# Five of eight multiplies by rstd go to GpSimd, and the norm's weights into the copy out of PSUM

**Profiler page.** One profiled execution on the slowest core, in us unless ns is written; L12 is line 12 of the kernel. 1 busy time (PEld: TensorE's weight loads), 2 busy tenths in 40 slices (PEclk: granted clock), 3 DMA queues, 4 the chain that ended last, 5 costly groups with the idle time before them and its releaser, 6 DMA issues.

```text
span 1794.6 us, 22200 instructions
## 1 busy us (share of the span) xinstructions
PE 1703.4 (95%) x8042; PEld 1375.9 (77%) x8042; DVE 880.5 (49%) x1414; ACT 707.8 (39%) x1183; POOL 141.8 (8%) x203
## 2 busy tenths in 40 slices
PE   8999988999999999999978999999998899999996
PEld 6666767888878888778866788888886688888885
DVE  3343255777773334666664544444226644444223
ACT  4543154444442223666664433223224522233221
POOL 1000000000000020355530000000002000000000
PEclk9999789999999999999999999999998899999998
DMA  4111012232323353112102132233321123322331
GB/s 168 59 36 48 24 59 80 93 97 97 102 82 106 94 126 112 48 48 62 46 24 94 63 101 93 93 97 102 94 94 47 36 94 96 103 93 94 98 102 47
DMA packets 56004, 145.90 MB, mean 81 GB/s; under 512 B 14032, under 2 KB 18800, under 8 KB 55680
## 3 DMA queue, kind: packets, MB, share of 16 engines
q1 hardware_dynamic: 54528, 141.58, 24.9%
q0 software_dynamic: 688, 2.31, 0.6%
q10 hardware_dynamic: 720, 1.10, 0.2%
HBM read 139.72 MB, written 2.10 MB: 79 GB/s over the span
## 4 chain that ended last, share of the span: by engine, by line
PE 87%; DVE 5%; ACT 4%; POOL 2%; issue 1%; DMA 0%; ACTq 0%; DVEq 0%
PE ps L1551 25%; PE ps L1552 25%; PE ps L1553 25%; POOL wlo L605 1%; DVE x L1199 1%; PE ps L1879 1%; PE ps L1917 1%; DVE hlo L1182 1%; PE ps L1677 1%; ACT whi L632 1%; ACT hhi L739 1%; PE ps L1784 1%; PE ps L1864 1%; DVE mt L1193 1%; PE ps L1865 1%
## 5 line engine op out<-in xcount | busy, mean ns | idle before, releaser
L1551 PE MATMUL ps<-hhi,whi 128*128 128x512 f32 x1520 | 616.0, 405 | 40.6 <-DVE hlo L1182 23.1
L1552 PE MATMUL ps<-hlo,whi 128*128 128x512 f32 x1520 | 597.5, 393 | 0.0
L1553 PE MATMUL ps<-hhi,wlo 128*128 128x512 f32 x1520 | 597.4, 393 | 0.0
L1036 DVE TENSOR_TENSOR wlo<-raw,whi 128x1024 fp32r<-128x1024 f32 x245 | 300.3, 1226 | 554.9 <-ACT whi L632 552.4
L632 ACT ACTIVATE whi<-raw 128x1024 fp32r<-128x1024 f32 x258 | 273.0, 1058 | 595.4 <-PE ps L1553 595.1
L1551 PEld LDWEIGHTS ps<-hhi,whi 128*128 128x128 f32 x1520 | 288.5, 190 | 122.4 <-issue 35.8
L1552 PEld LDWEIGHTS ps<-hlo,whi 128*128 128x128 f32 x1520 | 288.7, 190 | 62.1 <-issue 6.4
L1553 PEld LDWEIGHTS ps<-hhi,wlo 128*128 128x128 f32 x1520 | 288.6, 190 | 61.1
L1551 PE MATMUL ps<-ahi,whi 128*128 128x512 f32 x528 | 205.5, 389 | 1.9 <-DVE wlo L1036 1.9
L1553 PE MATMUL ps<-ahi,wlo 128*128 128x512 f32 x528 | 205.4, 389 | 0.0
L1552 PE MATMUL ps<-alo,whi 128*128 128x512 f32 x528 | 205.4, 389 | 0.0
(11 more groups left out here) (285 smaller groups left out, 1625.6 us busy)
## 6 DMA issues: line engine op xcount, KB each, us to landing
raw<-w_up_b SPq DMA_DIRECT2D x88, 512.0 KB, 3.4
raw<-w_up_a SPq DMA_DIRECT2D x44, 512.0 KB, 3.5
raw<-w_in_b SPq DMA_DIRECT2D x23, 512.0 KB, 3.5
raw<-w_in_a SPq DMA_DIRECT2D x19, 512.0 KB, 3.5
raw<-w_down_b SPq DMA_DIRECT2D x16, 512.0 KB, 3.4
raw<-w_out_a SPq DMA_DIRECT2D x8, 512.0 KB, 3.5
raw<-w_down_a SPq DMA_DIRECT2D x8, 512.0 KB, 3.4
raw<-w_out_b SPq DMA_DIRECT2D x8, 512.0 KB, 3.5
```

What stands on the lines that cost most here:

```text
L1036: dve.tensor_tensor(wlo[n % SPL][:, :], raw[n % RAW][:, :], whi[n % SPL][:, :].bitcast(f32), ALU.subtract).then_inc(lo_done, 1)
L1551: pe_.matmul(out, wh, hi, start=start, stop=False)
L1552: pe_.matmul(out, wh, lo, start=False, stop=False)
L1553: return pe_.matmul(out, wl, hi, start=False, stop=stop)
```

**Starting point.**

| | before |
|---|---|
| median of 3 runs (lowest to highest) | 1799.23 us (1797.2 to 1800.12) |
| profiled execution, its time / its span | 1796.35 us / 1794.6 us |
| TensorE matmul busy | 1703.4 us (95%) |
| VectorE busy | 880.5 us (49%) |
| ScalarE busy | 707.8 us (39%) |
| GpSimd busy | 141.8 us (8%) |
| idle of TensorE ahead of L1551's matmuls (hhi), most of it until VectorE's hlo | 40.6 us, of it 23.1 us |
| VectorE's multiply of post (L1193), its add (L1199), 32 each: median | 745 ns, 685 ns |

**Reference program.**

```python
def rmsnorm(x, g):
    xf = x.astype(jnp.float32)
    y = xf * lax.rsqrt(jnp.mean(xf * xf, axis=-1, keepdims=True) + RMS_EPS)
    return (y * g.astype(jnp.float32)).astype(x.dtype)

def second_block(x, norm_g, ...):
    h = x
    for layer in range(DEPTH_2):
        g = norm_g[layer]
        u = rmsnorm(h, g[0])
        m = mixer_fox_nsa(u, ...) if layer % 2 == 0 else mixer_pool(u, ...)   # mixer_pool ends in "y * scale"
        h = h + rmsnorm(m, g[1])
        u = rmsnorm(h, g[2])
        h = h + rmsnorm(swiglu(u, ...), g[3])
    return h
```

**Change tried.** GpSimd multiplies the tiles 1, 3, 5, 6 and 7 of each branch by `rstd`; VectorE keeps 0, 2 and 4, and all adds and low halves. The weights of the norm are now the scale of ScalarE's copy from PSUM to `mt`; for the pooling layer, whose copy has a scale of its own, VectorE forms the product of both once, at the start. The scale of the squares stays as it was. On GpSimd the multiplies of the second branch come ahead of the construction of `band` in program order.

```diff
+POST_POOL = [1, 3, 5, 6, 7]
...
+            def post(e):                                  # GpSimd
+                pool.wait_ge(rstd_ready, e + 1)
+                for m in POST_POOL:
+                    pool.tensor_tensor(tile(mt, m), tile(mt, m), rstd[:, :], ALU.mult).then_inc(post_pool, 1)
+
+            for e in (3, 5):
+                if ("post", e) in flow:
+                    post(e)
             if "pool" in names:
...
+            for e in (7, 9):
+                if ("post", e) in flow:
+                    post(e)
...
                 if p not in XMODE:                        # ScalarE
-                    act.activation(tile(mt, m), ps[:, bank, :], ACT.Copy, scale=scale).then_inc(evac[p], 1)
+                    gain = "pool_gain" if p == "pool" else GAIN[next(e for e in POSTS if STREAMED[e] == p)]
+                    act.activation(tile(mt, m), ps[:, bank, :], ACT.Copy, scale=col(gain, m)).then_inc(evac[p], 1)
...
                 if e == 0:                                # VectorE
                     dve.wait_ge(ld_gain, 16)
+                    dve.tensor_tensor(vec[:, NVEC:NVEC + KD], vec[:, VEC["pool_scale"]:VEC["pool_scale"] + KD],
+                                      vec[:, VEC["g11"]:VEC["g11"] + KD], ALU.mult).then_inc(gain_done, 1)
...
             def post(e):                                  # VectorE
                 dve.wait_ge(rstd_ready, e + 1)
-                base = 8 * POSTS.index(e)
+                base = (KD - len(POST_POOL)) * POSTS.index(e)
                 split = e + 1 in APPLIED
                 for m in range(KD + 1):
-                    if m < KD:
-                        dve.scalar_tensor_tensor(out=tile(mt, m), in0=tile(mt, m), scalar=col(GAIN[e], m),
-                                                 in1=rstd[:, :], op0=ALU.mult, op1=ALU.mult).then_inc(post_done, 1)
+                    if m < KD and m not in POST_POOL:
+                        dve.tensor_tensor(tile(mt, m), tile(mt, m), rstd[:, :], ALU.mult).then_inc(post_done, 1)
                     if m >= 1 and split:
                         lower(e + 1, 8 * APPLIED.index(e + 1), m - 1)
                     if m < KD:
-                        dve.wait_ge(post_done, base + m + 1)
+                        if m in POST_POOL:
+                            dve.wait_ge(post_pool, len(POST_POOL) * POSTS.index(e) + POST_POOL.index(m) + 1)
+                        else:
+                            dve.wait_ge(post_done, base + sum(i not in POST_POOL for i in range(m + 1)))
                         dve.tensor_tensor(tile(x, m), tile(x, m), tile(mt, m), ALU.add).then_inc(x_done, 1)
```

More of the change, by code:

```diff
@@ L130, in build @@
         ones = sb("ones", [P, P])
-        vec = sb("vec", [P, NVEC])
+        vec = sb("vec", [P, NVEC + KD])
         convw = sb("convw", [P, 4 * 2 * KF])
-        epsc = sb("epsc", [P, 32])
+        epsc = sb("epsc", [P, 32 - KD])
         invc = sb("invc", [P, MAXW])
@@ L248, in build @@
         h_hi, h_lo = sem("h_hi"), sem("h_lo")
-        post_done, x_done = sem("post_done"), sem("x_done")
+        gain_done, post_done, post_pool, x_done = sem("gain_done"), sem("post_done"), sem("post_pool"), sem("x_done")
         ld_x, ld_gain, ld_vec, ld_cmp = [sem(f"ld_x{m}") for m in range(KD)], sem("ld_gain"), sem("ld_vec"), sem("ld_cmp")
@@ L300, in col @@
         def col(name, t=0):
-            return vec[:, VEC[name] + t:VEC[name] + t + 1]
+            c = (NVEC if name == "pool_gain" else VEC[name]) + t
+            return vec[:, c:c + 1]
         def peel_of(p):
@@ L987, in pool_layer @@
                 p = "pool"
+                act.wait_ge(gain_done, 1)
                 act.wait_ge(B["rt"], 1)
@@ L1006, in pool_layer @@
                         split_hi(FIRST[p] + 3, 0)
-            act.dma_start(vec[:, :], vecs).then_inc(ld_gain, 16)
+            act.dma_start(vec[:, 0:NVEC], vecs).then_inc(ld_gain, 16)
             for m in range(0, KD, 2):
```

**Forecast.** It took a ring of ScalarE's high halves and VectorE's adds and low halves to bound the first three branches; 12 us lost there plus 2.3 us in the last made 14 us, hence 1813 us, between 1804 and 1819 in 8 of 10.

**Effect.** Change in run time: +0.79%.

| | before | after |
|---|---|---|
| median of 5 runs (lowest to highest) | 1797.2 us (1794.73 to 1800.12) | 1812.65 us (1809.75 to 1816.86) |
| ratio, 95% interval | | 1.0079 (1.006 to 1.0099) |
| span of the profiled execution | 1794.6 us | 1809.6 us |

What follows compares the result with a forecast made beforehand.

Steps and rivals of the forecast that it cites:

- The two engines exclude each other: All branches: VectorE instructions with two SBUF operands and GpSimd's exclude each other, as VectorE's 2.86 instead of 0.74 us showed.
- In the first three branches VectorE's multiply is hidden, and taking it away frees nothing: First three branches: VectorE's 0.74 us multiply lies beside ScalarE's 0.72 us, so taking five of eight away frees nothing.
- A ring of three: First three branches: VectorE's add, ScalarE's high half, VectorE's low half, 0.69 + 0.72 + 0.75 us, set 2.14 us a tile.
- Some 4 us lost in each of them, 12 us: First three branches: GpSimd's five multiplies each leave 0.5 to 1 us, 4 us a branch, 12 us for three.
- The construction of the pooling layer's band matrix collides about as much as it did: Pool's band construction, now behind GpSimd's multiplies, should collide about as much as before; no size given.
- Moving the weights shortens nothing: Weights of the norm: moving them shortens nothing on the path.
- In the last branch 6 us of GpSimd's multiplies come in for 3.7 us of VectorE's, 2.3 us lost: Last branch: five exposed 0.74 us multiplies come away, 3.7 us; GpSimd's five at 1.2 us add 6 us; 2.3 us lost.
- The sum: Whole kernel: 12 us lost in the first three branches and 2.3 us in the last, 14 us slower.

**Why the prediction was right, and where a size was off.**

The main cause of the slowdown: each multiply of GpSimd, which reads SBUF, holds up by about 1 us an instruction of VectorE that reads two operands from SBUF. While GpSimd's five multiplies ran, VectorE's adds took 1.63 and 1.76 instead of 0.69 us. The four branches together grew by 12.9 us. Five multiplies of constants in each branch, into tiles that nobody reads, slowed the kernel before by a factor of 1.0122 (1.0096 to 1.0149) by themselves; five memsets in their place left it at 0.9997 (0.9978 to 1.0016).

- **The two engines exclude each other: right.** It was read from one pair of instructions in the trace before, 2.69 us of GpSimd beside a VectorE multiply of 2.86 instead of 0.74 us. The Trainium skill, page "SBUF — State Buffer", section "Who interferes with whom", has VectorE's instructions with two SBUF inputs contend with GpSimd's instructions that read SBUF, not with those that only write it. The runs agree on both halves: 1.63 to 1.76 us beside multiplies of constants, 0.68 to 0.75 us beside memsets. VectorE's instructions with one operand in PSUM kept their time beside GpSimd's reads before the change (0.55 us, and 0.54 us without).
- **In the first three branches VectorE's multiply is hidden, and taking it away frees nothing: right.** With the five multiplies left out altogether and nothing in their place, the first branch still took 17.98 us, 18.03 before. A ring of three, VectorE's add, ScalarE's high half and VectorE's low half, sets its 2.15 us a tile.
- **Some 4 us lost in each of them, 12 us: right in size, in part by luck.** They grew by 3.89, 4.12 and 3.89 us, 11.9 together. The 4 us rested on 0.5 to 1 us a multiply, which was estimated and read from no row, with a part of each multiply hidden beside ScalarE's high half. In the first branch one multiply of the five was hidden almost whole (VectorE's instruction beside it grew by 0.13 us), and the others made an instruction of VectorE 0.94 to 1.07 us longer. The mean of 0.78 us a multiply of branch length lies in the middle of the estimate.
- **The construction of the pooling layer's band matrix collides about as much as it did: right.** The second branch, where it falls, was 20.81 - 18.03 = 2.78 us longer than the first before, and 24.93 - 21.92 = 3.01 us after.
- **Moving the weights shortens nothing: right for the time, not for the last branch.** Alone it gave a ratio of 1.0003 (0.9986 to 1.0021). The multiply by one factor is 0.05 us shorter than that by two, and the last branch, where the multiplies are exposed, became 0.48 us shorter.
- **In the last branch 6 us of GpSimd's multiplies come in for 3.7 us of VectorE's, 2.3 us lost: the direction right, both sizes off.** It grew by 0.97 us. Without the five multiplies it took 7.09 us, so 11.20 - 7.09 = 4.11 us came away: an exposed multiply costs 0.79 us up to the start of the add that waits for its result, not its 0.74, and the three that stay are shorter too. GpSimd put back 12.17 - 7.09 = 5.08 us, 1.02 us a multiply. The estimate of 1.2 us was half of a subtraction of 1024 columns that took 2.40 us.

The sum was 14 us; the branches grew by 12.9 us in the trace, and the time by a factor of 1.0079 (1.006 to 1.0099), 10.8 to 17.8 us of 1797.2.

**What to carry to other kernels.**

Before moving work from VectorE to GpSimd, look in the trace for a place where both already read SBUF at once, VectorE with two operands there, and see whether one of them takes its time plus the other's. If so, the two take turns at such instructions, and the slower one is the wrong place for the work: here a GpSimd multiply cost the last branch 1.02 us, where VectorE's own had cost 0.79 us. Where a chain runs through two engines in turn, an instruction that lies beside the other engine's part is worth nothing when it goes; a run that leaves it out altogether shows this (17.98 us a branch, 18.03 before). If GpSimd must work beside such a chain, give it instructions that only write, or a time at which VectorE reads from PSUM; a time at which nobody waits for VectorE's next instruction should do too, which was not tried.

**What was not expected of the hardware.**

The two engines took turns. With five multiplies of constants added to the kernel before, both had instructions ready all the time, and VectorE got in one instruction after each multiply of GpSimd: in the first branch the five multiplies spread over 8.5 us, and five instructions of VectorE grew by about 1 us each, rather than one by 5 us. GpSimd can be held up as well, by one row of the kernel before: its copy of three columns (128x3), begun 0.04 us after a VectorE subtraction of two SBUF operands, took 1.23 us like that subtraction, where a copy of one column had taken 0.19 us. GpSimd's memset of 128x1024 was shorter than estimated, 0.95 us each and five in 4.52 us, instead of 1.2 us each; it cost VectorE nothing measurable, though both write to SBUF at the same time.
